# Handing the second of two softmax scalings from VectorE to ScalarE in a two-block transformer kernel

### What does this kernel compute?

```python
def _masked_softmax(logits, mask):
    s = jnp.where(mask, logits, NEG_INF)
    m = jnp.max(s, axis=-1, keepdims=True)
    e = jnp.where(mask, jnp.exp(s - m), 0.0)
    return e / jnp.maximum(jnp.sum(e, axis=-1, keepdims=True), TINY)
```

### What does the change do?

In the gated and routed units VectorE scales only the first map of a unit. The second is scaled by ScalarE, in place, with an activation of the kind Copy whose scale is the column of `recip`. A new semaphore `inverted` tells it that the reciprocals are there, and it also waits until the first map is scaled, so that the count `normed` goes up in order. ScalarE does this for unit `i - 1` in step `i`, after the exponentials of unit `i` and ahead of the emptying of a bank and of the copies of unit `i - 2`. VectorE, before it scales the first map of a unit that follows a unit of these kinds, waits until the second map of that one is scaled.

```diff
+ROUTED = [u for u in range(N_UNITS) if UNITS[u].kind in ("nsa", "moba")]
...
+        inverted = sem("inverted")
...
+                def second_scaled(u):
+
+                    m = (2 * u + 1) % STATS
+                    a = ring[:, 2 * SLOT_OF[u] + 1, 0:tiles_of(UNITS[u])]
+                    act.wait_ge(inverted, layer * len(ROUTED) + (ROUTED.index(u) + 1))
+                    act.wait_ge(normed, at + (2 * u + 1))
+                    act.activation(a, a, ACT.Copy, scale=recip[:, m:m + 1]).then_inc(normed, 1)
+
...
                     closed = [name for name in STREAM if i == PIECE_STEP[name] + 1]
+                    if i - 1 in ROUTED:
+                        second_scaled(i - 1)
                     for name in closed:
                         out_of(name)
...
-                    dve.reciprocal(recip[:, col], denom[:, col])
+                    ins = dve.reciprocal(recip[:, col], denom[:, col])
+                    if x.kind != "diff":
+                        ins.then_inc(inverted, 1)
...
-                    for b in range(2):
-                        a = ring[:, pb + b, 0:width]
-                        dve.tensor_scalar(a, a, recip[:, m + b:m + b + 1], None, ALU.mult).then_inc(normed, 1)
+                    if u - 1 in ROUTED:
+                        dve.wait_ge(normed, at + 2 * u)
+                    a = ring[:, pb, 0:width]
+                    dve.tensor_scalar(a, a, recip[:, m:m + 1], None, ALU.mult).then_inc(normed, 1)
```

### What did one profiled run look like?

How to read it: one execution, slowest core, us unless ns; L and a number is a source line. 1 busy time by engine, 2 the same in 40 slices (tenths; PEclk the granted TensorE clock), 3 DMA queues, 4 the chain that set the end, 5 groups by cost and what they waited for, 6 DMA issues and landing times.

```text
span 3220.6 us, 41650 instructions
## 1 busy us (share of the span) xinstructions
PE 3161.6 (98%) x14512; PEld 2521.1 (78%) x14512; DVE 2015.5 (63%) x3096; ACT 773.8 (24%) x1508; POOL 289.5 (9%) x226
## 2 busy tenths in 40 slices
PE   8999999999999999999999999999999999999998
PEld 6766888887668888888887788888888887788887
DVE  6677655676776556645467865445645477764546
ACT  5576100035761000100014430001200044320003
POOL 2100000021000000200012410001000014300001
PEclk9999999999999999999999999999999999999999
DMA  7211322233112222222222222222222222222232
GB/s 249 81 59 60 101 98 95 94 131 98 53 60 101 96 94 97 91 100 92 99 91 93 71 85 97 97 94 91 93 98 98 87 97 85 76 88 98 92 98 71
DMA packets 86879, 301.97 MB, mean 94 GB/s; under 512 B 9387, under 2 KB 10155, under 8 KB 86488
## 3 DMA queue, kind: packets, MB, share of 16 engines
q1 hardware_dynamic: 81300, 287.68, 27.0%
q10 hardware_dynamic: 5444, 12.52, 1.2%
HBM read 298.03 MB, written 6.06 MB: 94 GB/s over the span
## 4 chain that ended last, share of the span: by engine, by line
PE 90%; DVE 4%; ACT 2%; issue 2%; DVEq 1%; DMA 1%; ACTq 0%; SPq 0%
PE acc L627 20%; PE acc L629 20%; PE acc L628 20%; PE acc L1089 2%; PE acc L791 2%; PE acc L1091 2%; PE acc L1090 2%; PE acc L731 2%; PE acc L732 2%; PE acc L730 2%; PE acc L793 2%; PE acc L792 2%; PE outp L1020 1%; PE score L982 1%; PE trans L994 1%
## 5 line engine op out<-in xcount | busy, mean ns | idle before, releaser
L1780 DVE TENSOR_TENSOR wL<-wraw,wH 128x1024 fp32r<-128x1024 f32 x412 | 530.7, 1288 | 31.3 <-issue 0.6
L627 PE MATMUL acc<-opH,wH 128*128 128x512 f32 x1280 | 497.9, 389 | 0.0
L628 PE MATMUL acc<-opL,wH 128*128 128x512 f32 x1280 | 497.9, 389 | 0.0
L629 PE MATMUL acc<-opH,wL 128*128 128x512 f32 x1280 | 497.9, 389 | 0.0
L627 PE MATMUL acc<-hidH,wH 128*128 128x512 f32 x1072 | 417.0, 389 | 0.0
L628 PE MATMUL acc<-hidL,wH 128*128 128x512 f32 x1072 | 417.0, 389 | 0.0
L629 PE MATMUL acc<-hidH,wL 128*128 128x512 f32 x1072 | 417.0, 389 | 0.0
L1775 DVE CAST wH<-wraw 128x1024 fp32r<-128x1024 f32 x412 | 292.8, 711 | 133.7 <-PE acc L629 115.4
L1651 ACT ACTIVATE big<-acc 128x512 f32<-128x512 f32 x84 | 50.5, 601 | 1162.1 <-PE acc L629 1156.0
L629 PEld LDWEIGHTS acc<-opH,wL 128*128 128x128 f32 x1280 | 240.2, 188 | 50.0
L628 PEld LDWEIGHTS acc<-opL,wH 128*128 128x128 f32 x1280 | 240.2, 188 | 49.8
(11 more groups left out here) (379 smaller groups left out, 5036.3 us busy)
## 6 DMA issues: line engine op xcount, KB each, us to landing
wraw<-in_weights SPq DMA_DIRECT2D x507, 512.0 KB, 3.3
wraw<-in_weights SPq DMA_DIRECT2D x32, 384.0 KB, 3.0
big<-bias_scratch ACTq DMA_DIRECT2D x10, 512.0 KB, 3.6
big<-in_par ACTq DMA_DIRECT2D x2, 1536.0 KB, 6.6
bias_scratch<-bias_rows SPq DMA_DIRECT2D x8, 320.0 KB, 8.4
big<-in_x SPq DMA_DIRECT2D x4, 512.0 KB, 8.8
mixT<-bias_scratch ACTq DMA_DIRECT2D x2, 1024.0 KB, 5.8
out_x<-big SPq DMA_DIRECT2D x8, 256.0 KB, 2.6
```

The costliest lines, as they stand in the source:

```text
L627: pe.matmul(accum[:, :], wH[:, slot, w], hi[:, k, :], start=k == 0, stop=False)
L628: pe.matmul(accum[:, :], wH[:, slot, w], lo[:, k, :], start=False, stop=False)
L629: mm = pe.matmul(accum[:, :], wL[:, slot, w], hi[:, k, :], start=False, stop=k == n - 1)
L1780: dve.tensor_tensor(wL[:, slot, :], wraw[:, slot, :], wH[:, slot, :].bitcast(F32), ALU.subtract).then_inc(split_done, 1)
```

### How long did it take before?

| | |
|---|---|
| median of three runs | 3223.28 us (3221.17 to 3229.8) |
| the profiled execution | 3222.37 us |
| its span in the trace | 3220.6 us |
| TensorE busy | 3161.6 us, 98% |
| VectorE busy | 2015.5 us, 63% |
| ScalarE busy | 773.8 us, 24% |
| the scalings L2116 in it | 96, two in each of 24 units of each of two layers |

### Faster or slower?

About level: a run takes 0.32% more time than it did.

The changed kernel takes **3232.43 us** (median of 9 runs, 3230.81 to 3236.34) against 3221.27 us for the kernel before beside it (9 runs, 3218.66 to 3229.8). The ratio is 1.0032, 95% interval 1.0024 to 1.0041: 11 us slower, and slower by more than nothing. The forecast was 3233.0 us. The profiled execution took 3232.58 us, 10.2 more than that of before.

A forecast was written before the change was run, and what follows sets the result against it. TensorE, busy for 98% of the span, was taken to bound the kernel. Terms summed to 4.85 us a layer, 9.7 in both; 3222.4 plus this gave 3232.1, the median 0.9 higher, so 3233.0 us; range 3225 to 3240.

The forecast's parts named there:

- What bounds the kernel: Whole kernel: TensorE busy 98% of the span, so VectorE savings count only where TensorE waits for VectorE.
- VectorE's relief: Rival: earlier maxima and scores outweigh ScalarE's added work, so not slower, 3221.5 us; chance 5%.
- Gated group 1: First four gated units: 1.46 us inserted ahead of copies, minus 0.5 for VectorE's lighter queue, +1.0 us a layer.
- Gated group 2: Second four gated units: ScalarE idles for unit 7's first map, then scales, delaying copies and values; +1.7 us a layer.
- Gated group 3: Third four gated units: scalings partly covered by idle gaps, 0.8 and 0.5 us by layer, +0.65 in the mean.
- Gated group 4: Fourth four gated units: later units wait longer for VectorE and TensorE than what is inserted; 0 us.
- first routed group: First group of routed units: idle gaps cover the inserted scalings but for about 0.1 us a layer.
- End: End of the routed units: scalings of units 46 and 47 delay the last transposes, 0.52 and 0.85, +1.4 us a layer.
- Lateness: Rival: after the gated units, stretches where TensorE waits for VectorE absorb 3.35 us a layer, giving 3226 us; chance 15%.
- The granted clock: Rival: new stalls make the clock fall more often, 3.6 us more a layer, giving 3240 us; chance 10%.
- The words of the change: Rival: the two scalings only follow each other on two engines, never side by side; already in the sum, no chance given.

The follow-up runs named there:

- left_out: Kernel before with the second scaling of the gated and routed units left out on both engines; -0.5 us, ratio 0.9989 to 1.0008.
- queue_load: Kernel before plus, at the change's place on ScalarE, an activation of the same width from a constant to spare memory, waiting for no other engine; +6.2 us.
- own_count: The change, but the second map has its own count, so ScalarE waits for the reciprocals only and VectorE for nothing new; +5.7 us against the kernel before.
- only_gated: The change in the 16 gated units of a layer alone, the routed units as before; +7.7 us against the kernel before.

### Why was the prediction right, point by point?

**What bounds the kernel.** Right. TensorE's 98% with no slack in the gated units made every delay of a copy a delay of the end. VectorE's relief, costed at nothing but for 0.5 us in group 1 of each layer, is worth 0.5 us in all (left_out), and nearly all of it in that group.

**Gated group 1, 1.0 us.** It came at 1.11. The step for VectorE's relief was mis-sized: I gave it half of the pair's 1.08 us, 0.5; left_out shows 0.27. The first scaling of that unit alone is no half of the pair:

```profile
124.35 2.05 POOL L2551 TENSOR_TENSOR big<-big,small 128x512 f32<-128x512 f32 x2 [1.14 <-DVE small L2088]
...
125.75 0.80 DVE L2133 TENSOR_SCALAR big<-big,small 128x256 f32<-128x256 f32 x1
```

The inserted work, 1.46 us by widths, was a little too high: queue_load, without relief, gives 1.27.

**Gated group 2, 1.7 us.** Came at 1.82 and 1.80, with the parts as named: ScalarE's idle time 0.76 us where 0.75 was worked out, the scaling 0.63 from start to start. (Added up they give 1.38 us where the prediction wrote 1.42; the 1.7 stays.) This is the place where the new wait costs: own_count takes 0.7 us off.

**Gated group 3, 0.65 us.** The mean was sized low, 0.65 and 1.04. I had the first layer at 0.8 and the second at 0.5; the order was the other way round. I had counted idle gaps, but not ScalarE's wait for the first map, which stands here too (0.36 us at 160.51). own_count, without it, gives 0.26 and 0.37.

**Gated group 4 and first routed group.** Nothing, as said.

**End, 1.4 us.** 1.63 and 1.67. The stretch from the `opH` copies to the transposes grew by 0.96 us where I had 0.85: ScalarE starts 0.58 us after VectorE's first map starts, not 0.50. The rest, about 0.7, comes ahead of those copies; I had 0.52 there, the length of unit 46's scaling in the queue alone. own_count, 0.88 and 0.91, and queue_load, 0.56 and 0.60, show how much of the end is waiting and how much is queue.

**The rivals.** Lateness was not taken up further on: only_gated keeps its 7.7 us. The granted clock between 118 and 175 us stayed at 1.00, in 215 to 275 at 0.94, and the places account for 10.8 of the 11.2 us without it. By the traces it fell a little more often in the second layer, 0.94 against 0.96 between 855 and 945 us, far from the 7 us that this rival asked for. VectorE's relief is 0.5 us. The words of the change, that the engines scale side by side, are met only with an own count, and own_count is 5.5 us cheaper for it.

In sum the prediction's terms were each within 0.4 us (by its own figure for the second layer, 0.5 for group 3, within 0.6), and nearly all on the low side; the missing part is mostly ScalarE's wait for the first map at places where I had left it out or short. The total of 9.7 us is 1.1 below the places' 10.8. That the time itself came within 0.6 us of the 3233.0 is luck in part: the three runs of the kernel before that I started from had a median of 3223.28 us, 2.0 above the nine beside the change, and the cost, 9.7 against 11.2, was 1.5 too low.

### What carries over to other kernels?

Before moving an operation to an engine that looks idle, list what is queued behind the new place and how much idle time lies between it and the next thing that the bounding engine needs; an engine busy for 25% of the span held TensorE by most of what was inserted ahead of a tight copy, 1.27 of 1.46 us in the first group. A count that must go up in order across two engines makes the second one wait for the first: give each its own, or put the operation behind the urgent copies. Ask first what the relief is worth by leaving the operation out, here 0.5 us, and that bound ends the discussion. Even where it is 8 us, look at what the relieved engine waits for next, and at the granted clock beside the time.

### What did the runs show of the hardware?

A scaling of 128 x 256 took 0.80 us on VectorE at 125.75, while GpSimd ran its L2551 for part of that time, and again 0.80 at 152.84 beside the same line. It took 0.35 at 289.63, where GpSimd did not run:

```profile
289.63 0.35 DVE L2133 TENSOR_SCALAR big<-big,small 128x256 f32<-128x256 f32 x1
```

The pair at 125.46 in the kernel before took 1.08 us, so its second half cost only about 0.3 and the relief was smaller than half. The Trainium skill, "SBUF — State Buffer", SBUF: two separate sides, says that VectorE, in some forms, and GpSimd lock a shared port pair for a whole instruction. These rows agree with that but don't prove it. ScalarE beside the same GpSimd work kept its length: its exponential of 128 x 384 took 0.60 us at 124.86, where the mean of that width is 609 ns.
